# Modulation rows of the gate phases as split products with four cond columns, their parts made on GpSimd

## What was changed

The eight rows of the gate phases become products of split parts. GpSimd copies the raw row granule to a high part and subtracts for a low part, in a weight slot that the next granule takes over; cond's high and low parts stand as four columns. A row is then 16 float32r matmuls, and a 4 x 2 matmul folds the four rows to two as it turns them. ScalarE evacuates the row ahead of the Exp and there splits the granule that takes the slot; the granules' low parts (six of them) go from VectorE to GpSimd; the turn stands behind the first fill instead of the last.

```diff
-            units += gate_units(n, j) + [("row", m, 0, 0)] + FILLS[n, j] + [("turn", m, 0, 0)]
+            units += gate_units(n, j) + [("row", m, 0, 0)] + FILLS[n, j][:1] + [("turn", m, 0, 0)] + FILLS[n, j][1:]
...
+BEHIND_ROW = {1: 4, 2: 5, 3: 6, 4: 7, 5: 8, 7: 9}
+ROW_SLOT_OF = [BEHIND_ROW.get(i, BEHIND_ROW.get(i + 1)) for i in range(2 * NLB)]
...
-ON_DVE = sorted([0, 4, 5, 6, 7, 8, 9, *DVE_SPLITS, *HALVES, *AFTER_POOL, LAST_SPLITS[-1]])
+ON_DVE = sorted([0, *DVE_SPLITS, *HALVES, *AFTER_POOL, LAST_SPLITS[-1]])
...
                 if kind == "row":
-                    row_product(bank[P_BANK[p]][0:2, 0:2 * P], n).then_inc(p_ready, 1)
+                    pe.wait_ge(row_parts, n - FIRST_MODS + 1)
+                    s = slot(ROW_SLOT_OF[n - FIRST_MODS])
+                    for i in range(2 * KT):
+                        v = slice(i // 2 * 2 * P, (i // 2 + 1) * 2 * P)
+                        last = pe.matmul(bank[P_BANK[p]][0:4, 0:2 * P], cond_parts[:, i // 2, :], (w_hi, w_lo)[i % 2][:, s, v],
+                                         start=i == 0, stop=i == 2 * KT - 1)
+                    last.then_inc(p_ready, 1)
                     return
...
                 for d in range(2):
                     col = 8 * d + pair
                     link(act.activation(lru_m[:, d, :], lru_a[:, d, :], ACT.Tanh, scale=half_rate[:, col:col + 1]))
+                evacuate_row(FIRST_MODS + pair)
+                if pair in BEHIND_ROW:
+                    act.wait_ge(p_ready, UNIT["row", FIRST_MODS + pair, 0, 0] + 1)
+                    split_hi(BEHIND_ROW[pair])
                 for d in range(2):
                     col = 8 * d + pair
                     act.activation(lru_a[:, d, :], lru_a[:, d, :], ACT.Exp, scale=neg_rate[:, col:col + 1]
                                    ).then_inc(gates_ready, 1)
                 if j == 1 and n < NLB - 1:
                     u_split_hi(n + 1, 1)
-                evacuate_row(FIRST_MODS + pair)
...
-                    for w in NEXT_GRANULES["gates", (2 * n + j - 1) // 2, 1 - j] if s else []:
-                        split_lo(w)
...
+            def row_split(i):
+
+                q, w = Q["mod", 0, FIRST_MODS + i], ROW_SLOT_OF[i]
+                src = raw[:, q % 2, :]
+                pool.wait_ge(raw_landed[q % 2], LANDED[q])
+                pool.wait_ge(*released(w - 3))
+                if i and ROW_SLOT_OF[i - 1] == w:
+                    pool.wait_ge(p_ready, UNIT["row", FIRST_MODS + i - 1, 0, 0] + 1)
+                link(pool.tensor_copy(w_hi[:, slot(w), :], src))
+                pool.tensor_tensor(w_lo[:, slot(w), :], src, w_hi[:, slot(w), :].bitcast(F32), ALU.subtract
+                                   ).then_inc(row_parts, 1)
+
             split_next(("rec", 1))
-            for k in range(KT - 1):
-                store_h(k)
+            link(pool.tensor_copy(cond_parts[:, :, 0:2], cond[:, :, :]))
+            link(pool.tensor_tensor(cond_parts[:, :, 2:4], cond[:, :, :], cond_parts[:, :, 0:2].bitcast(F32), ALU.subtract))
+            for i in range(2 * NLB):
+                row_split(i)
+                if i:
+                    store_h(i - 1)
+                if i in BEHIND_ROW:
+                    split_lo(BEHIND_ROW[i])
```

More of the change, by code:

```diff
@@ L60 @@
 EDGES = [(w, w // 2, w // 2 - 1) for w in WINDOWS]
-NC = C_EDGE + sum(a + b for _, a, b in EDGES)
+C_FOLD = C_EDGE + sum(a + b for _, a, b in EDGES)
+NC = C_FOLD + 2
 NPOS = 4 * GRID_H + 4 * GRID_W
@@ L150 @@
 MODS_BEHIND = {("rec", 2): (8, 9), ("gates", 1): (9, 10), ("rec", 3): (10, 11), ("gates", 2): (11, 12),
-               ("branch", 0): (12, 13), ("gates", 3): (13, 14), ("branch", 1): (14, 15), ("branch", 2): (15, 16),
+               ("branch", 0): (12, 13), ("gates", 3): (13, 15), ("branch", 1): (15, 16),
                ("branch", 3): (16, 17)}
@@ L759, in program @@
     cond = place("cond", [P, KT, 2], F32, region(KT * 2 * 4))
+    cond_parts = place("cond_parts", [P, KT, 4], F32R, region(KT * 4 * 4))
     modv = place("modv", [P, 2, 48, 2], F32, region(2 * 96 * 4))
@@ L788, in program @@
         w_hi_ready = sem("w_hi_ready")
+        row_parts = sem("row_parts")
         w_lo_dve, w_lo_pool = sem("w_lo_dve"), sem("w_lo_pool")
@@ L955, in load @@
                     elif before[0] == "mod" and MOD[before] < FIRST_SUM:
-                        sp.wait_ge(p_freed, UNIT["turn", MOD[before], 0, 0] + 1)
+                        sp.wait_ge(p_ready, UNIT["turn", MOD[before], 0, 0] + 1)
                     elif before[0] == "mod":
@@ L1213, in unit @@
                     pe.wait_ge(p_freed, UNIT["row", n, 0, 0] + 1)
-                    row = raw[0:2, Q["mod", 0, n] % 2, :]
+                    row = raw[0:4, Q["mod", 0, n] % 2, :]
                     for c in range(2):
-                        last = pe.transpose(bank[P_BANK[p]][:, 2 * c:2 * c + 2], row[:, c * P:(c + 1) * P], const[0:2, 0:2])
+                        last = pe.matmul(bank[P_BANK[p]][:, 2 * c:2 * c + 2], row[:, c * P:(c + 1) * P],
+                                         const[0:4, C_FOLD:C_FOLD + 2], start=True, stop=True)
                     last.then_inc(p_ready, 1)
@@ L1633, in evacuate_row @@
                 act.wait_ge(p_ready, p + 1)
-                act.activation(raw[0:2, Q["mod", 0, m] % 2, 0:2 * P], bank[P_BANK[p]][0:2, 0:2 * P], ACT.Copy
+                act.activation(raw[0:4, Q["mod", 0, m] % 2, 0:2 * P], bank[P_BANK[p]][0:4, 0:2 * P], ACT.Copy
                                ).then_inc(p_freed, 1)
@@ L1728, in _ @@
                         evacuate(fill)
-                    take_turn(FIRST_MODS + 2 * n + j)
-                    split_next(("gates", n, j))
+                        if fill == FILLS[n, j][0]:
+                            take_turn(FIRST_MODS + 2 * n + j)
+            split_next(("gates", NLB - 1, 1))
             for n in range(1, 4):
@@ L2697, in _ @@
             split_lo(1)
+            pool.wait_ge(cond_ready, 1)
             pool.wait_ge(lam_inverse, 1)
@@ L2768, in _ @@
             upto(ENDLESS)
-NEXT_GRANULES = {("rec", 0): [], ("rec", 1): [2, 3], ("gates", 0, 0): [4], ("gates", 0, 1): [5], ("gates", 1, 0): [6],
-                 ("gates", 1, 1): [7], ("gates", 2, 0): [8], ("gates", 2, 1): [9], ("gates", 3, 0): [],
-                 ("gates", 3, 1): [10], ("branch", 1): [11], ("branch", 2): [12], ("branch", 3): [13]}
+NEXT_GRANULES = {("rec", 0): [], ("rec", 1): [2, 3], ("gates", 3, 1): [10], ("branch", 1): [11], ("branch", 2): [12], ("branch", 3): [13]}
 WEIGHTS = set(WEIGHT.values())
@@ L2855, in constants @@
         edge += [w / (w - t) for t in range(1, right + 1)]
-    out = np.concatenate([np.eye(P), np.tile(np.array(edge)[None], (P, 1)), emb(GRID_H), emb(GRID_W)], axis=1)
+    fold = (np.arange(P)[:, None] % 2 == np.arange(2)[None]).astype(np.float32)
+    out = np.concatenate([np.eye(P), np.tile(np.array(edge)[None], (P, 1)), fold, emb(GRID_H), emb(GRID_W)], axis=1)
     return np.ascontiguousarray(out.astype(np.float32))
```

## What the kernel has to compute

```python
def modulation(cond, w, b):
    m = jax.nn.silu(cond) @ w + b
    return jnp.split(m[:, None, :], N_MOD, axis=-1)

def rglru_direction(u, wa, ba, wx, bx, lam, h0, reverse):
    ...
    r = jax.nn.sigmoid(ra + ba.astype(jnp.float32))
    i = jax.nn.sigmoid(ix + bx.astype(jnp.float32))
    log_a = -LRU_C * r * jax.nn.softplus(-lam.astype(jnp.float32))
    a = jnp.exp(log_a)
    b = jnp.sqrt(-jnp.expm1(2.0 * log_a)) * (i * u32)
    a_cum, b_cum = lax.associative_scan(_lin_combine, (a, b), reverse=reverse, axis=1)
```

## The kernel as it stood

| | |
|---|---|
| time, median of 3 | 2267.27 us |
| profiled execution: its time, its span | 2266.86 us, 2265.1 us |
| PE (TensorE) busy | 2231.6 us, 99% |
| DVE (VectorE) busy | 1374.7 us, 61% |
| ACT (ScalarE) busy | 884.2 us, 39% |
| POOL (GpSimd) busy | 713.9 us, 32% |

### Profiler output for the unedited kernel

The page is one execution under the profiler, slowest core; times in us unless marked ns, Lnnn a source line. Parts: engine busy times, 40 slices in busy tenths (PEclk is TensorE's granted clock), DMA queues, the critical chain, the costliest instruction groups (busy, mean ns, idle before and its releaser), DMA issues.

```text
span 2265.1 us, 31519 instructions
## 1 busy us (share of the span) xinstructions
PE 2231.6 (99%) x12816; PEld 2174.0 (96%) x12816; DVE 1374.7 (61%) x2288; ACT 884.2 (39%) x1226; POOL 713.9 (32%) x310
## 2 busy tenths in 40 slices
PE   8999999999999999999999999999999999999998
PEld 4988899999999999999999998999999999999998
DVE  6589855768757656533476687888365244443246
ACT  4587863344111111232353545654443323111134
POOL 3500021542121021332553545542353334121232
PEclk9999999999999999999999999999999999999999
DMA  9323233341433233433343454352343143321323
GB/s 306 120 76 106 96 129 138 127 152 63 134 109 125 94 98 112 132 129 103 112 140 122 150 171 136 130 198 80 124 155 131 56 135 126 112 75 56 102 94 121
DMA packets 211697, 276.12 MB, mean 122 GB/s; under 512 B 4776, under 2 KB 194784, under 8 KB 211040
## 3 DMA queue, kind: packets, MB, share of 16 engines
q1 hardware_dynamic: 183056, 224.36, 30.1%
q10 hardware_dynamic: 26768, 40.30, 5.1%
q0 software_dynamic: 1728, 9.44, 1.0%
HBM read 245.76 MB, written 28.32 MB: 121 GB/s over the span
## 4 chain that ended last, share of the span: by engine, by line
PE 85%; DVE 6%; issue 3%; ACT 2%; POOL 2%; DMA 1%; SPq 0%; ACTq 0%; POOLq 0%; DVEq 0%
PE bank L1042 82%; PE bank L1072 1%; DVE y L2142 1%; PE bank L1097 1%; POOL acc L2682 1%; POOL w_lo L2665 1%; ACT w_hi L1488 1%; DMA mod_stage<-in_l_mod_w 0%; DMA raw<-in_l_ffn_w_out 0%; DVE hid_lo L2465 0%; DVE pool_sum L2551 0%; DVE w_lo L2217 0%; PE bank L1117 0%; DVE y L2127 0%; DVE y L2485 0%
## 5 line engine op out<-in xcount | busy, mean ns | idle before, releaser
L1042 PE MATMUL bank<-mv_hi,w_hi 128*128 128x384 f32 (+2 forms) x2736 | 925.4, 338 | 7.6 <-ACT y L1808 4.1
L1042 PE MATMUL bank<-mv_lo,w_hi 128*128 128x384 f32 (+2 forms) x2736 | 918.4, 336 | 0.0
L1042 PE MATMUL bank<-mv_hi,w_lo 128*128 128x384 f32 (+2 forms) x2736 | 918.2, 336 | 0.0
L2665 POOL TENSOR_TENSOR w_lo<-raw,w_hi 128x2048 fp32r<-128x2048 f32 x106 | 491.4, 4641 | 1167.3 <-ACT w_hi L1488 1099.6
L1042 PEld LDWEIGHTS bank<-mv_hi,w_hi 128*128 128x128 f32 x2736 | 515.2, 188 | 14.0 <-issue 8.7
L1042 PEld LDWEIGHTS bank<-mv_lo,w_hi 128*128 128x128 f32 x2736 | 515.3, 188 | 0.8
L1042 PEld LDWEIGHTS bank<-mv_hi,w_lo 128*128 128x128 f32 x2736 | 515.1, 188 | 0.0
L1488 ACT ACTIVATE w_hi<-raw 128x2048 fp32r<-128x2048 f32 x159 | 299.6, 1908 | 393.1 <-DMA raw<-in_l_ffn_w_out 219.5
L1042 PE MATMUL bank<-hid_hi,w_hi 128*128 128x384 f32 (+2 forms) x1056 | 361.5, 342 | 6.4 <-DVE hid_lo L2465 3.1
L2485 DVE TENSOR_TENSOR y<-y,bank 128x384 f32<-128x384 f32 (+2 forms) x480 | 258.6, 553 | 160.3 <-PE bank L1042 160.3
L1042 PE MATMUL bank<-hid_hi,w_lo 128*128 128x384 f32 (+2 forms) x1056 | 355.7, 337 | 0.0
(11 more groups left out here) (163 smaller groups left out, 1831.5 us busy)
## 6 DMA issues: line engine op xcount, KB each, us to landing
raw<-in_l_ffn_w_in SPq DMA_DIRECT2D x92, 1024.0 KB, 5.1
raw<-in_l_ffn_w_out SPq DMA_DIRECT2D x46, 1024.0 KB, 4.9
raw<-in_l_mod_w SPq DMA_DIRECT2D x42, 1024.0 KB, 5.1
residual<-y ACTq DMA_DIRECT2D x10, 1536.0 KB, 6.9
x_old<-residual ACTq DMA_DIRECT2D x10, 1536.0 KB, 7.0
raw<-in_l_w_in SPq DMA_DIRECT2D x8, 1024.0 KB, 5.5
mod_stage<-in_l_mod_w SPq DMA_DIRECT2D x6, 1024.0 KB, 12.3
raw<-in_l_w_out SPq DMA_DIRECT2D x6, 1024.0 KB, 5.4
```

Source lines behind the costliest of these rows:

```text
L1042: last = pe.matmul(out, w, x, start=start and n == 0, stop=stop and n == len(steps) - 1)
L2665: pool.tensor_tensor(w_lo[:, slot(w), :], raw[:, q % 2, :], w_hi[:, slot(w), :].bitcast(F32), ALU.subtract).then_inc(w_lo_pool, 1)
```

## Timing with the edit

New time over old: 1.0194, so slower.

The kernel became slower: 2313.77 us in the median of five runs against 2267.27 us for the kernel before, a ratio of 1.0194 with a 95% interval of 1.0178 to 1.0209. The prediction was 2258 us, with a range of 2253 to 2264.

A forecast was written before the change was run, and what follows sets the result against it. TensorE, busy 99% of the span, was taken to bound the kernel where the change acts: 2267.3 us less 13.6 us of shorter rows plus about 4 us of new waits gives 2258 us, range 2253 to 2264.

The forecast's parts named there:

- TensorE's saving: Gate phases: eight modulation rows as split matmuls take 1.9 us instead of 3.6, saving 13.6 us; unscaled only 6 us.
- GpSimd's copy and subtract fit in the 12 us of gate units: Gate phases: GpSimd's copy (4.64 us) and subtract (estimated 3) for a row fit within TensorE's 12 us of gate units.
- The scans come later by the high split alone: VectorE, waiting on ScalarE only 0.30 us and losing its low splits, runs scans later only by ScalarE's high split (1.92).
- The waits that were predicted: Two pairs with two fills before the next block's gates: later second u_hi split delays u_lo, about 2 us each.
- The strongest way to the other side: GpSimd late with rows and granules, raw buffers late; TensorE waits 2.5 us per pair beyond its saving, near 2274 us.

## Review

### Why the prediction was wrong

**The main cause.** GpSimd's copies and subtracts read SBUF, and while one of them runs, VectorE's instructions with two inputs from SBUF stand still. VectorE had almost no time to spare in the early gate pairs (busy 26.06 of 27.00 us in the second), so the standing still made it the engine that sets their pace (31.37 of 32.00 us in a pair with the change, TensorE 24.51). GpSimd worked 92 us more, VectorE's instructions became some 63 us longer in sum (49 us more busy time, and 13.7 us of subtracts that it no longer had), and the kernel took 46.5 us longer. With the rows' parts cut to a sixteenth and the granules' low parts back on VectorE the kernel took 2266.1 us; with the whole change it took 2313.77 us. Of the two parts, the rows' parts are the larger: cutting them alone gave 2275.88 us, moving the granules alone 2299.98 us. And when GpSimd was kept busy just as long with fills, which read nothing, VectorE's scans kept their 2.33 us and the kernel took 2271.99 us instead of 2299.98.

**TensorE's saving: right for the rows, not for the turn.** The prediction put a split row at 1.9 us instead of 3.6, eight times. With GpSimd's work out of the way a row of 16 matmuls took 1.83 us (2.03 at one row), against 3.55 before. But the sum put the turn, which grew from two matmuls to four, at nothing: it took 0.60 us instead of 0.28, 2.6 us in all eight.

**"GpSimd's copy and subtract fit in the 12 us of gate units": the step that failed.** The sum asked only whether GpSimd is done in time for TensorE, and it nearly always was: TensorE waited for a row's parts once, 3.9 us. (The copy, put at an estimated 3 us, took 2.23 us in the median, so the sizes were not the fault.) It did not ask what GpSimd takes from VectorE meanwhile. A scan of 2.33 us took 6.64 us when it met a subtract of 4.62 us, and ended 2.14 us behind it.

**"The scans come later by the high split alone": wrong for the same reason.** VectorE was in fact without slack in the early pairs. From 142 to 219.5 us of the kernel before it was busy 75.20 of 77.50 us. The prediction named its one wait of 0.30 us and drew from it only that a later ScalarE makes the scans later; the same wait says that VectorE was nearly full. Taking six subtracts of 2.28 us from it looked like relief; each came back as one of 4.6 to 5.2 us on GpSimd, and in five of the six cases VectorE's conv beside it lost 4.2 us to it (5.5 us for one instruction of 1.3).

**The waits that were predicted: right in size, half right in their reason.** Two waits of about 2 us for u_lo, in the pairs with two fills, showed as 2.4 and 1.7 us once GpSimd's work was out of the way, and three fills hid the third, as predicted. The reason given was that ScalarE's second copy of u to its high part comes later. That holds for the second wait, where VectorE waited 1.2 us for ScalarE. At the first, VectorE came straight from a granule's subtract, and u_lo was done at 155.87 us instead of 155.66: TensorE was merely there sooner. Not predicted were 4.0 us at the last pair, where ScalarE's turn frees a bank only behind the Sqrt and a table load, and the clock: behind this wait matmuls of 384 columns started every 0.32 us, the 1.2 GHz level of the granted clock, until about 317.5 us, and then every 0.17 us again, at 2.4 GHz. So with the rows' parts nearly free and the granules' low parts back on VectorE the change was worth about 1 us in the stretch: 14 us of shorter rows less 2.6 us of turns, 7.3 us of new waiting and, by difference, some 3 us of clock. The runs cannot tell that from zero (ratio 0.9997, 0.9988 to 1.0006), and it is not 9 us.

**The strongest way to the other side** was named as GpSimd running late, 2.5 us per pair and 2274 us. Lateness without contention cost little: with the granules' low parts on VectorE and fills in place of the rows' copy and subtract, TensorE waited 4.8 us at one row, and the kernel took 2271.99 us. With copy and subtract in their place it waited 11.9 us at two rows, in a kernel that lost 32 us. The mechanism that mattered was not named: between the whole change and the kernel with both parts off GpSimd lie 47.7 us.

**Where the 46 us went.** TensorE idled 39.0 us instead of 0.9 in the stretch around the gate pairs, and was busy 8.4 us longer in spite of 14 us of shorter rows, since the granted clock there was 0.93 instead of 1.00. So 38.0 of the 46.4 us are waiting. The other 8.4 us are what is left when the rows' saving (14 us off) meets the turn's four matmuls (2.6 us on) and the fallen clock, which by difference cost some 20 us; that last figure is worked out, not measured alone.

The Trainium skill, page "SBUF — State Buffer", section "Who interferes with whom", says that a VectorE instruction with two SBUF inputs contends with a GpSimd instruction that reads SBUF, but not with one that only writes it. The runs here agree on both halves: 6.64 us beside a subtract, 2.33 us beside fills. The section "Summary: rules for kernel authors" of the same page of the Trainium skill says that of the two the second to issue is blocked fully until the first finishes. The first pair agrees: the scan issued 0.12 us behind the subtract and ended 2.14 us behind its end. The TENSOR_SCALAR of the conv, which has one input, says nothing on this: it kept its 814 ns, but it never started beside a running GpSimd instruction.

### What to carry to other kernels

Before work goes from VectorE to GpSimd, or new work to an idle GpSimd, look at what VectorE does at that moment: if it runs two-input instructions and its busy time nearly fills the stage, much of GpSimd's reading is paid for by VectorE (here some 63 us for 92). GpSimd's idle share is no measure of free room; before the change it was idle for most of each pair. In a trace, a mean length that grows with an unchanged shape gives this away, while the waits between engines name only its consequences.

### What the runs showed of the hardware that was not expected

- VectorE's TENSOR_TENSOR, SCALAR_TENSOR_TENSOR and TENSOR_TENSOR_SCAN, with two inputs from SBUF, all took longer beside a GpSimd copy or subtract: means of 2244, 2456 and 3397 ns instead of 1358, 1285 and 2325.
- GpSimd's own instructions beside VectorE's vary too: its copies of 128x2048 took 1.89 us at the shortest, 2.23 us in the median and 3.52 us at the longest, its row subtracts 4.56 to 5.61 us. The longest copy started at 170.54 us, 0.50 us behind a VectorE scan, and ended 1.70 us behind that scan's end, which looks like the same standing still the other way round.
- Idle stretches were followed by a lower clock. With the rows' parts cut to a sixteenth and the granules' low parts back on VectorE, the 4.0 us wait was followed by a granted clock of 0.50 from 312.84 to 316 us and 1.00 from 318 us on; the 2.4 us wait by 0.65 from 156 to 160 us; the 1.7 us wait by 1.00.
